# Transformer layer on eight cores: second norm turned by a diagonal matmul, weight units reordered, last units cut smaller

**Profiler page.** How to read it: one execution, slowest core, us unless ns; L and a number is a source line. 1 busy time by engine, 2 the same in 40 slices (tenths; PEclk the granted TensorE clock), 3 DMA queues, 4 the chain that set the end, 5 groups by cost and what they waited for, 6 DMA issues and landing times.

```text
span 721.6 us, 6729 instructions; the slowest of 8 cores (715.9 to 721.6 us)
## 1 busy us (share of the span) xinstructions
PE 591.6 (82%) x2532; PEld 460.0 (64%) x2532; DVE 558.0 (77%) x425; ACT 329.3 (46%) x330; POOL 52.3 (7%) x49
## 2 busy tenths in 40 slices
PE   4499999898677759677663789998898999999997
PEld 4388878686455537445452667665677677777775
DVE  2885877877759997877878679877777778777777
ACT  3013131145453313333314266666556677777774
POOL 0020212050101000000006300000000000000000
PEclk9557777889999756897965899999998999999999
DMA  8999999999999999999999899999999999999993
GB/s 276 340 344 339 338 331 341 334 342 339 328 339 334 342 338 341 343 338 346 343 338 341 272 296 317 344 344 343 340 331 337 340 344 340 327 346 340 342 344 122
DMA packets 33260, 237.52 MB, mean 329 GB/s; under 512 B 3878, under 2 KB 3910, under 8 KB 4684
## 3 DMA queue, kind: packets, MB, share of 16 engines
q1 hardware_dynamic: 32976, 235.48, 96.4%
q10 hardware_dynamic: 252, 1.61, 0.8%
HBM read 236.56 MB, written 0.52 MB: 329 GB/s over the span
## 4 chain that ended last, share of the span: by engine, by line
DMA 39%; PE 24%; DVE 17%; issue 8%; ACT 8%; POOL 3%; POOLq 0%; SPq 0%; ACTq 0%; DVEq 0%
DMA raw<-in_w 18%; DMA raw<-in_wo 9%; DVE w_lo L677 9%; ACT w_hi L504 7%; DMA raw<-in_ada 6%; PE ps L326 6%; PE ps L332 6%; PE ps L327 6%; DMA raw<-in_qkv 5%; DVE acc L696 5%; PE ps L354 3%; POOL xt L907 2%; PE ps L401 2%; PE ps L413 1%; DVE acc L690 1%
## 5 line engine op out<-in xcount | busy, mean ns | idle before, releaser
L677 DVE TENSOR_TENSOR w_lo<-raw,w_hi 128x2048 fp32r<-128x2048 f32 (+1 forms) x138 | 309.9, 2259 | 121.8 <-ACT w_hi L504 107.4
L504 ACT CAST w_hi<-raw 128x2048 fp32r<-128x2048 f32 (+1 forms) x138 | 257.6, 1882 | 234.3 <-DMA raw<-in_qkv 113.6
L326 PE MATMUL ps<-w_hi,act_hi 128*128 128x512 f32 x448 | 195.0, 435 | 58.5 <-ACT w_hi L504 51.6
L696 DVE SCALAR_TENSOR_TENSOR acc<-raw,cond,acc 128x1024 f32<-128x1024 f32 x154 | 189.6, 1281 | 6.6 <-DMA raw<-in_ada 5.3
L327 PE MATMUL ps<-w_hi,act_lo 128*128 128x512 f32 x448 | 191.0, 426 | 0.0
L326 PEld LDWEIGHTS ps<-w_hi,act_hi 128*128 128x128 f32 x448 | 93.6, 209 | 90.2 <-issue 62.0
L332 PE MATMUL ps<-w_lo,act_hi 128*128 128x512 f32 x448 | 130.9, 420 | 6.4 <-DVE w_lo L677 6.0
L332 PEld LDWEIGHTS ps<-w_lo,act_hi 128*128 128x128 f32 x448 | 88.9, 203 | 36.0 <-DVE w_lo L677 17.5
L327 PEld LDWEIGHTS ps<-w_hi,act_lo 128*128 128x128 f32 x448 | 94.0, 210 | 19.9
L326 PE MATMUL ps<-w_hi,hid_hi 128*128 128x512 f32 x128 | 51.5, 403 | 1.3 <-ACT w_hi L504 1.0
L327 PE MATMUL ps<-w_hi,hid_lo 128*128 128x512 f32 x128 | 50.3, 393 | 0.0
(11 more groups left out here) (95 smaller groups left out, 271.7 us busy)
## 6 DMA issues: line engine op xcount, KB each, us to landing
raw<-in_w SPq DMA_DIRECT2D x94, 1024.0 KB, 13.7
raw<-in_ada SPq DMA_DIRECT2D x88, 1024.0 KB, 13.9
raw<-in_qkv SPq DMA_DIRECT2D x24, 1024.0 KB, 14.1
raw<-in_wo SPq DMA_DIRECT2D x16, 1024.0 KB, 14.2
raw<-in_w SPq DMA_DIRECT2D x4, 512.0 KB, 9.9
xt<-in_xt ACTq DMA_DIRECT2D x1, 1536.0 KB, 9.5
out_y<-y SPq DMA_DIRECT2D x2, 256.0 KB, 2.0
cols<-in_cols SPq DMA_DIRECT2D x1, 61.5 KB, 6.4
```

The lines of the kernel that those rows point to most:

```text
L326: pe.matmul(ps[:, bank, :], hi[:, k, :], w_hi[:, w % SPLIT_HI, k, :], start=first and k == 0, stop=False)
L504: act.copy(flat(w_hi[:, w % SPLIT_HI, 0:chunks(m), :]), raw_of(m)).then_inc(hi_ok, 1)
L677: dve.tensor_tensor(flat(w_lo[:, w % SPLIT_LO, part, :]), raw_of(n), flat(w_hi[:, w % SPLIT_HI, part, :]).bitcast(F32), ALU.subtract).then ...
L696: ins = dve.scalar_tensor_tensor(dst, src[:, e, :], c, dst, ALU.mult, ALU.add)
```

**Starting point.**

| | before |
|---|---|
| median of 3 runs, us | 720.2 (719.07 to 723.42) |
| profiled execution, span of the slowest core, us | 721.6 |
| spans of the 8 cores, us | 715.9 to 721.6 |
| PE / DVE / ACT / POOL busy | 82% / 77% / 46% / 7% |
| HBM traffic | 237.52 MB, mean 329 GB/s |

**Computes.**

```python
cond = silu(c)
sh1, sc1, g1, sh2, sc2, g2 = split(cond @ ada_w + ada_b, 6)    # ada_w: 2048 x 12288
h = rmsnorm(x, ln1_g) * (1 + sc1) + sh1
o = swa_sink_mixer(h, w_qkv, q_g, k_g, sinks, rel_bias)        # w_qkv: 2048 x 3072
x = x + g1 * (o @ w_o)                                         # 2048 x 2048
h = rmsnorm(x, ln2_g) * (1 + sc2) + sh2
x = x + g2 * (square(relu(h @ mlp_w1)) @ mlp_w2)               # 2048 x 8192, 8192 x 2048
```

**Modification.** The second norm: x1 is multiplied on TensorE by a diagonal matrix that holds the root (diag_2), which turns and scales it in one step; VectorE (blocks 0 and 2) and ScalarE (1 and 3) read the result from PSUM, apply scale and shift and write xt. The order: all shift units are spread among the w_o units, so w1 follows w_o at once, and the eight units of the last gate come after the w1 and w2 units of blocks 0, 1, 2, 4, 6, 8, 10 and 12. The end: the last w2 units are cut into halves and two quarters, output column block 0 is finished first, and the gate and residual are done in three pieces on VectorE and GpSimd.

```diff
...
 NADA = len(ADA)
-LATE = (1, 2, 3, 4, 5, 6)
 A_G1, A_SH2, A_G2 = DB, 2 * DB, 2 * DB + DB // 2
...
 START = (KB, VB, QB, QB + 1)
+
+
+LAST, HALF = FB - 1, UK // 2
+TAIL = ((LAST, 0, HALF, 0), (LAST, HALF, UK, 0), (LAST - 1, 0, HALF, 1), (LAST - 1, HALF, UK, 1),
+        (LAST, 0, HALF, 1), (LAST, HALF, HALF + 1, 1), (LAST, HALF + 1, UK, 1))
+OUT = ((0, UW, 1), (UW, UW + UW // 2, 6), (UW + UW // 2, OWN, 6))
+GATE_AFTER = (0, 1, 2, 4, 6, 8, 10, 12)
+assert OB == 2 and len(GATE_AFTER) == AU and GATE_AFTER[-1] < LAST - 2
...
         for kq in range(KQ):
-            s += [a.pop(0), ("wo", cb, kq)]
-    late = iter(ada(A_G2))
+            s += [a.pop(0) for _ in range(1 + kq % 2)] + [("wo", cb, kq)]
+    assert not a
+    gate = ada(A_G2)
     for j in range(FB):
         w = [("w1", j, kq) for kq in range(KQ)]
-        if j == 0:
-            s += a + w[:2] + [next(late)] + w[2:] + [next(late)]
+        if j == LAST:
+            before = s.pop()
+            s += w + [before, ("w2", j - 1, 0)]
         else:
-            before = [s.pop()] if j == FB - 1 else []
-            s += w + before + [("w2", j - 1, ob) for ob in range(OB)]
-        if j in LATE:
-            s.append(next(late))
-    return s + [("end", ob, half) for ob in range(OB) for half in range(2)]
+            s += w + [("w2", j - 1, ob) for ob in range(OB) if j]
+        if j in GATE_AFTER:
+            s.append(gate.pop(0))
+    assert not gate
+    return s + [("end", e, 0) for e in range(len(TAIL))]
...
+def tail_at(e):
+
+    return (e, 0) if e < 5 else (5, UW * (e - 5))
+
+
 def sums(g):
...
         hid_lo = sb("hid_lo", [P, 2, UK, P], F32R, at=late)
-        y = sb("y", [P, OB, UW], at=late)
-        x1n = sb("x1n", [P, DB, UW], at=late)
+        y = sb("y", [P, OWN], at=late)
+        x1_sq = sb("x1_sq", [P, UW], at=late)
+        diag_2 = sb("diag_2", [P, P], at=late)
         late.close()
...
             sem(n) for n in ("s_ok", "max_ok", "exp_ok", "prob_ok", "pt_mm", "pt_ok", "o_mm", "o_hi", "o_ok"))
-        x1_ok, x1_sq_ok, x1_ms_ok, x1_rs_ok, x1n_ok, x1t_mm, x1t_ok = (
-            sem(n) for n in ("x1_ok", "x1_sq_ok", "x1_ms_ok", "x1_rs_ok", "x1n_ok", "x1t_mm", "x1t_ok"))
-        full2_ok, act2_hi_ok, act2_ok = sem("full2_ok"), sem("act2_hi_ok"), sem("act2_ok")
+        x1_ok, x1_sq_ok, x1_ms_ok, x1_rs_ok, diag_2_ok, x1t_mm = (
+            sem(n) for n in ("x1_ok", "x1_sq_ok", "x1_ms_ok", "x1_rs_ok", "diag_2_ok", "x1t_mm"))
+        full2_dve_ok, full2_act_ok, act2_hi_ok, act2_ok = (
+            sem(n) for n in ("full2_dve_ok", "full2_act_ok", "act2_hi_ok", "act2_ok"))
         relu_ok, hid_sq_ok, hid_mm, hid_hi_ok, hid_ok = (
             sem(n) for n in ("relu_ok", "hid_sq_ok", "hid_mm", "hid_hi_ok", "hid_ok"))
-        y_ok = sem("y_ok")
+        gated, y_ok, y_last = sem("gated"), sem("y_ok"), sem("y_last")
...
         def chunks(n):
-            return UK // 2 if STREAM[n][0] == "end" else UK
+            kind, e, _ = STREAM[n]
+            return TAIL[e][2] - TAIL[e][1] if kind == "end" else UK
...
                 if kind == "end":
-                    src = w2_d[FB - 1, i, :, UNIT // 2 * j:UNIT // 2 * (j + 1)]
+                    row, at = tail_at(i)
+                    src = tail_d[row, :, at:at + UW * chunks(n)]
                 else:
...
                 sp.dma_start(raw_of(n), src).then_inc(raw_in[n % RING], 16)
-            for ob in range(OB):
-                sp.wait_ge(y_ok, ob + 1)
-                sp.dma_start(out[:, UW * ob:UW * (ob + 1)], y[:, ob, :]).then_inc(y_out, 16)
-            sp.wait_ge(y_out, 16 * OB)
+            for o, (c0, c1, _) in enumerate(OUT[:-1]):
+                sp.wait_ge(y_ok, o + 1)
+                sp.dma_start(out[:, c0:c1], y[:, c0:c1]).then_inc(y_out, 16)
+            sp.wait_ge(y_out, 16 * len(OUT))
...
                 if kind == "end":
-                    pe.wait_ge(hid_ok, FB)
-                    part = slice(UK // 2 * j, UK // 2 * (j + 1))
-                    sides, banks = [(hid_hi[:, (FB - 1) % 2, part, :], hid_lo[:, (FB - 1) % 2, part, :])], (4 + i,)
-                    first, last = False, j == 1
+                    src, k0, k1, ob = TAIL[i]
+                    pe.wait_ge(hid_ok, src + 1)
+                    sides, banks = [(hid_hi[:, src % 2, k0:k1, :], hid_lo[:, src % 2, k0:k1, :])], (4 + ob,)
+                    first, last = False, src == LAST and k1 == UK
                 pe.wait_ge(hi_ok, w + 1)
...
             attention_slots(upto, attention)
-            for g in range(A_G1 + 2, A_G2 - 1):
-                upto(ADA_END[g])
+            for g in range(A_G1 + 2, A_G2):
+                upto(min(ADA_END[g], WO_END))
                 ada_sum(g)
             upto(WO_END)
-            for q in range(DB):
-                pe.wait_ge(x1n_ok, q + 1)
-                transposes(q, x1n[:, q, :]).then_inc(x1t_mm, 1)
+
+            def turn_x1(q):
+                for i in range(UK):
+                    mm = pe.matmul(ps[:, q, P * i:P * (i + 1)], x1[:, UW * q + P * i:UW * q + P * (i + 1)], diag_2[:, :],
+                                   start=True, stop=True)
+                mm.then_inc(x1t_mm, 1)
+
+            pe.wait_ge(diag_2_ok, 1)
+            for q in range(DB - 1):
+                turn_x1(q)
             upto(AT["w1", 0, 0] + 1)
-            ada_sum(A_G2 - 1)
+            turn_x1(DB - 1)
...
                 hidden_transposes(j)
-                if j == LATE[-1] + 1:
+                if j == GATE_AFTER[-1] + 1:
                     ada_sum(A_G2)
...
                 act.wait_ge(x1_ok, cb + 1)
-                act.activation(x1n[:, cb, :], x1[:, UW * cb:UW * (cb + 1)], ACT.Square,
+                act.activation(x1_sq[:, :], x1[:, UW * cb:UW * (cb + 1)], ACT.Square,
                                accum_out=x1_ss[:, cb:cb + 1]).then_inc(x1_sq_ok, 1)
...
             for at, task, i in sorted([(ADA_END[A_G1 + q] + 6, take_gate, q) for q in range(1, DB)]
-                                      + [(AT["wo", cb, KQ - 1] + 4, square_x1, cb) for cb in range(DB)],
+                                      + [(AT["wo", cb, KQ - 1] + (4 if cb < DB - 1 else 2), square_x1, cb) for cb in range(DB)],
                                       key=lambda t: t[0]):
-                upto(min(at, WO_END))
+                upto(at)
                 task(i)
-            act.wait_ge(x1_rs_ok, 1)
-            for q in range(DB):
-                act.activation(x1n[:, q, :], x1[:, UW * q:UW * (q + 1)], ACT.Copy, scale=x1_stat[:, 2:3]).then_inc(x1n_ok, 1)
-            for q in range(DB):
+
+            def modulate_2(q):
                 act.wait_ge(x1t_mm, q + 1)
-                act.copy(xt[:, UK * q:UK * (q + 1), 0:TOK], ps[:, q, :].rearrange("p (k n) -> p k n", k=UK)).then_inc(
-                    x1t_ok, 1)
+                for i in range(UK):
+                    k = UK * q + i
+                    ins = act.activation(xt[:, k, 0:TOK], ps[:, q, P * i:P * (i + 1)], ACT.Identity, scale=scale[:, 1, k:k + 1],
+                                         bias=mod[:, KC * COL_SEC[SH2] + k:KC * COL_SEC[SH2] + k + 1])
+                ins.then_inc(full2_act_ok, 1)
             def high_part_2(q):
-                act.wait_ge(full2_ok, q + 1)
+                if q % 2:
+                    act.wait_ge(full2_act_ok, q // 2 + 1)
+                else:
+                    act.wait_ge(full2_dve_ok, q // 2 + 1)
                 act.copy(act_hi[:, UK * q:UK * (q + 1), 0:TOK], xt[:, UK * q:UK * (q + 1), 0:TOK]).then_inc(act2_hi_ok, 1)
+            upto(AT["w1", 0, 1] + 1)
             high_part_2(0)
+            act.wait_ge(cols_taken, A_G2)
+            modulate_2(1)
             high_part_2(1)
+            high_part_2(2)
             upto(AT["w1", 0, 2] + 1)
-            high_part_2(2)
+            modulate_2(3)
             high_part_2(3)
...
                 squared_relu(j)
-                if j == LATE[-1] + 2:
+                if j == GATE_AFTER[-1] + 2:
                     for ob in range(OB):
...
             upto(len(STREAM))
+            c0, c1, _ = OUT[-1]
+            act.wait_ge(y_last, 1)
+            act.dma_start(out[:, c0:c1], y[:, c0:c1]).then_inc(y_out, 16)
...
-            tasks = sorted([(ADA_END[g] + 5, take_cols, g) for g in range(A_G1 + 1, A_SH2)] + [(ADA_END[A_SH2] + 2, take_cols, A_SH2)]
-                           + [(AT["wo", cb, KQ - 1] + 3, residual_1, cb) for cb in range(DB)],
+            tasks = sorted([(ADA_END[g] + 5, take_cols, g) for g in range(A_G1 + 1, A_SH2)] + [(ADA_END[g] + 2, take_cols, g) for g in range(A_SH2, A_G2)]
+                           + [(AT["wo", cb, KQ - 1] + 3, residual_1, cb) for cb in range(DB - 1)],
                            key=lambda t: t[0])
...
                 task(i)
-            upto(WO_END + 3)
+            upto(WO_END)
+            residual_1(DB - 1)
+            upto(AT["w1", 0, 0] + 1)
             dve.wait_ge(x1_sq_ok, DB)
...
```

(71 more changed lines are left out.)

**Predicted.** The prediction took the weight stream to bound the kernel, with gains only at its pause and behind its last unit: 720.2 - 3 (pause at the second norm) - 1.2 (tail) = 716.0 us, 8 in 10 between 711.5 and 720.5.

**Outcome.** Slower: a run takes 0.88% more time than it did.

The changed kernel is slower: 728.59 us median (728.32 to 729.86) against 721.81 us for the kernel before in the same comparison. The ratio is 1.0088 with a 95% interval of 1.0057 to 1.0118. The forecast was a gain, 716.0 us, with 711.5 to 720.5 as its range. The kernel before ran from 719.07 to 730.52 us here; executions in the chip's slower state, in which the cores of one die are granted a lower clock, are left out of every ratio, so a ratio can differ a little from the quotient of the medians.

What follows compares the result with a forecast made beforehand.

Steps and rivals of the forecast that it cites:

- What bounds the kernel: Whole kernel: the weight stream bounds it, DMA share 1.00 at 339 GB/s from 560 to 640 us, TensorE close behind.
- The moments at the norm: Second norm: norm about 24 us later, near 392 us; w1 starts near 402, its fourth unit ends near 413 to 417.
- The old pause: Stream pause at the second norm before the change: 3.9 us lost from 405 to 425 us, about 0.5 us around it.
- The step that failed: Stream during the second norm: buffered and split weight units bridge most of it, so the pause shrinks by 3 us.
- six slots and one split unit: Weights ahead of w1 at the second norm, claimed to bridge most of the stretch; a 1 MB unit costs about 3.1 us.
- The tail: Behind the transposes, 706 to 717.74 us: smaller pieces shorten what follows TensorE and a little waiting, 1.2 us gained.
- The strongest way to the other side: After the second norm: w1's four units at the lower clock add some 5 us, giving 725 us; chance of slower 0.06.

**Why the prediction was wrong.**

The main cause of the slowdown is that two groups of eight weight units were moved. Undoing both moves, with everything else of the change in place, took the kernel from 1.0105 to 0.9964 of the kernel before. The larger part is the new order at the second norm, where the shift units (the adaLN units of the last shift group, which VectorE multiplies whatever the norm does) went from between w_o and w1 to ahead of the last w_o unit. With the gate units in their old places this move is the difference between 0.9964 and 1.0083 of the kernel before, 8.7 us of 732.8; on the kernel before, with nothing else changed, it gave 1.0179. The later places of the last gate's units gave 1.0045 on the kernel before, and 1.0080 against 0.9964 on the changed kernel with the shift units back (8.5 us, though in two comparisons). So on the changed kernel either move alone costs nearly as much as both, and undoing one of them gives back only 0.22 to 0.25%. The two losses overlap; they do not add.

Below, "the pause" is the part of the weight stream that is missing between 370 and 480 us against the core's full rate, in us, as the mean of the eight cores; the first relu is the end of w1 block 0. The kernels with a part of the change undone or alone were measured on two chips where the kernel before took 732.3 and 732.8 us instead of 721.8.

- **What bounds the kernel was right, almost to the end.** The forecast said that the weight stream does, and that the change can act only where the stream pauses and behind its last unit. The DMA share of the slowest core from 480 to 660 us is 1.00 after too. Behind 668 us compute alone sets the time of the changed kernel, which the forecast did not see.
- **The moments at the norm were right.** It put w1's start near 402 us and the end of its fourth unit at 413 to 417 us; on the slowest core they came at 403.15 and 415.13. The last w_o unit ended at 393.19, forecast near 392.
- **The old pause was read only in part.** The forecast took it from the chain that GpSimd modulated, waited 9.74 us and modulated again, and did not ask for what. GpSimd waited for the columns of the last shift group: VectorE had multiplied the last of their units by 389.4 us, but TensorE summed them only behind w1's first unit, from 399.34 us. So two w1 units ran before the second half of the norm (from 394.41 to 404.07), and the 43 us from w_o to the first relu held waits that were not GpSimd's work.
- **The step that failed is what the stream does meanwhile.** The forecast said that six slots and one split unit bridge most of the norm, so that the pause shrinks by 3 us. It went from 3.1 to 10.2 us. Seven units are 22 us of stream. But by the end of the last w_o split (387.7 us) about half of what the six slots held had already landed: from there to 402 us the stream moved 4.3 MB on the slowest core, one unit freed at 396.8 us included, which is 12.6 us at the full rate. Then it moved 14 GB/s until VectorE had split the second w1 unit at 407.36. The shift units are work that VectorE does without the norm: before, seven of the queue's waits from 370 to 420 us ended with such products, 4.5 us at the longest; after, seven ended with a weight split, the longest 10.2 us (before, four, 7.7 us at the longest). Moving eight units took 8 x 3.1 = 25 us of cover away to make the stretch from w_o to the first relu 21 us shorter (from 43 to 22 us). The forecast had both numbers, 24 us later and the end near 415 us, and still booked a gain. It also read the pause from the slowest core of before (about 4 us by DMA share, where the mean of the eight cores is 2.2 by the same measure), so on most cores there was less to win than the sum assumed.
- **A repair by slots alone does nothing.** With the first two splits of w1 moved into VectorE's gaps the pause stayed at 10.1 us and the time at 1.0139. What goes with the pause is how late TensorE reaches the end of w1 block 0, counted in units of the stream. Take the run with both moves undone (first relu at 415.6 us, pause 1.2 us), add the delay of the first relu, and add one unit (3.1 us) where a gate unit no longer stands inside block 0: that gives the pause of each of the seven other runs within 2.3 us.
- **The gate units were left out of the forecast.** It said that no bytes move out of the stream and stopped there. The spread takes one unit from the middle of w1 block 0, so TensorE ends block 0 with unit 123 of the stream where it was unit 124, and there is one more unit (3.1 us) behind the first relu, while that relu comes no earlier (416.3 with the late gate, 415.6 with the early one, shift units in their old place). And the row sums, four products and their biases, now stand two blocks before the end, where they took TensorE from 673.35 to 677.46, 4.1 us, at a time when it has no slack left: in all six kernels with the late gate units at most 18% of the slowest core's chain from 660 us on waits for weights, in the four with the early gate 34 to 69%. Behind 660 us the stream is missing for 13.9 to 14.7 us in those six and for 10.5 to 12.1 us in those four. From the first relu to the last it is 295.0 us with the late gate and 290.8 with the early one. No run moved the unit or the sums alone, so how these 4.2 us divide is not shown.
- **The tail was mis-sized.** Forecast: 1.2 us less. Measured: 19.2 us from the last relu to the end before, 19.3 after, and 18.9 for the changed kernel with the old tail. On VectorE the last gate (two pieces of 256 columns) and the last residual (256 columns) take 1.49 us, where gate and residual of a whole block of 512 columns took 1.39 us.
- **The strongest way to the other side was the wrong one.** It was w1's four units at the lower clock, 0.43 us a matmul, for 725 us. In the measured execution they ran at 0.23 us a matmul from the second matmul on (405 to 415 us at a granted clock of 1.00), and the loss came all the same; that 725 lies near the measured time is luck. In the repeat of the changed kernel the slowest core was granted 0.54 from 405 to 410 us, so there the lower clock may have taken its part, but with both moves undone the slowest core was granted 0.60 and 0.71 from 400 to 410 us and the pause was 1.2 us.

With both moves undone, diagonal norm and new tail together are 0.36% faster than before, and as the tail gives nothing from the last relu on, the likely source is the norm, where the pause is 1.2 us. The gain is not seen everywhere: with the gate units late and the shift units in their old place, the new norm and tail gave 1.0080 and the old ones 1.0045, with intervals that overlap. The norm alone on the kernel before was not run.

**What to carry to other kernels.**

Where a weight stream through a ring of buffers bounds a kernel, count a serial stage (a norm) in stream units: how far in the stream is the consumer when the stage is over, before and after. Count the ring by the bytes that are still to land when the stage begins, not by its slots. Units whose consumer does not depend on the stage belong in its shadow, where they keep freeing slots, and shortening the stage pays only beyond the cover that is taken from it. The same holds at the end: late side work costs where no slack is left.

**What the runs showed of the hardware.**

The last residual on VectorE, 128x256 with both inputs in SBUF, took as long as one of 128x512 had before (0.72 against 0.69 us). GpSimd was adding another 128x256 piece at that time, from 723.25 to 723.97 us (start, duration, engine and line):

```profile
723.54 0.72 DVE L941 TENSOR_TENSOR y<-g,x 128x256 f32<-128x256 f32 x1
```

```profile
723.25 0.72 POOL L983 TENSOR_TENSOR y<-g,x 128x256 f32<-128x256 f32 x1 [2.35 <-DVE g L932]
```

VectorE's piece starts 0.29 us after GpSimd's and ends 0.29 us after it. An estimate for 256 columns by themselves, from 0.69 us for 512 columns and 2.29 us for the 2048 of a weight split, is 0.42 us, so it took 0.30 us longer. In five kernels with this tail it took 0.72 to 0.74 us. The Trainium skill, "SBUF — State Buffer", section "Who interferes with whom", says that VectorE and GpSimd share one pair of ports and that it is locked, not divided; its section "SBUF: two separate sides" counts VectorE operations with two SBUF inputs among those that take the lock. By that, VectorE was blocked until GpSimd was done, at 723.97; with 0.42 us behind that it would have ended at 724.39, and it ended at 724.26. The numbers agree to 0.13 us; no run here moved GpSimd's part away alone. By the same figures VectorE alone, done with the gate at 723.51, would have ended the whole add at about 724.2 us. So splitting the final add between the two engines bought nothing.
